# The way up of two MLPs as seven block products in place of eight, in chunks of 512 features

## The chip, the cores and the metric

The kernel runs on one core of a Trainium2 chip. The metric is device time in microseconds (us). The engines are named as the profile names them: PE is TensorE (matmuls), PEld its weight loads, DVE is VectorE, ACT is ScalarE, POOL is GpSimd, SP issues DMAs. SBUF is the working memory, PSUM the memory that matmuls write.

## What is computed

A two-layer block (attention in layer 0, a gated recurrence in layer 1) is followed by a second block. Each of the two layers ends with the same MLP on 1024 tokens of 1024 features, with 4096 hidden features. This is all that the change touches:

```python
def rms_norm(x, g):
    xf = x.astype(jnp.float32)
    y = xf * lax.rsqrt(jnp.mean(xf * xf, axis=-1, keepdims=True) + EPS) * g.astype(jnp.float32)
    return y.astype(x.dtype)

def squared_relu_mlp(h, w_up, w_down):
    return jnp.square(jax.nn.relu(h @ w_up)) @ w_down
...
    for l in range(DEPTH):
...
        x = x + jnp.concatenate([mixed, mo], axis=-1) @ w_out[l]
        x = x + squared_relu_mlp(rms_norm(x, mlp_norm[l]), w_up[l], w_down[l])
```

## The kernel before

All tensors lie with features on the 128 partitions and 1024 tokens along the free side, so X is 8 tiles of 128x1024. To keep f32 precision with fast matmuls, every operand is split into a rounded part and a rest (hi and lo, type fp32r), and a product is three matmuls: hi by hi, hi by lo, lo by hi. A "job" (`job_part`, L604) makes one 128x1024 tile of output: for each of 8 blocks of 128 in the depth and each half of 512 tokens, three matmuls of 128x128 by 128x512 into one of two PSUM buffers of G, 48 matmuls in all.

An MLP (`mlp` on each engine) runs in 4 chunks of 1024 hidden features, first 8 jobs of the way up (`up`), then 8 of the way down (`down`). SP loads 512 KB of weights for each job; POOL splits them (`split`, L495: a cast to whi, then a subtraction to wlo, both 128x1024), two jobs ahead. After an up job, ACT takes the ReLU out of PSUM into T (L1598) and squares it into Uhi (L1600); DVE squares T in place (L2280) and subtracts to Ulo (L2283). After a down job, DVE multiplies by r2, the squared inverse of the norm (L2294), and adds to X (L2297). The norm's scale is thus applied after the way down, off the way of the first up jobs; r2 is made while the second pair of up jobs runs (`sum_squares` on PE, a square root on ACT at L1607, a reciprocal on DVE at L2302).

Ahead of an MLP stands `wo_mem`, 8 short jobs of 24 matmuls. DVE adds each to X (L2243); ACT scales the tile to Hhi (L1585) and squares it (L1589); DVE makes Hlo (L2232) and adds up the squares (L2238). Behind the MLP the last 8 down jobs are followed by the same steps for the next stage (`add_last_and_split`). Every engine works through its own queue in program order; semaphores tie the queues together. A PE job waits for its weights (w_split), for the last reader of its PSUM buffer (evac) and, block by block, for its operand.

## Time and profile before

| | us |
|---|---|
| median of 3 runs | 3522.73 (3520.83 to 3523.55) |
| span of the profiled execution | 3520.9 |
| PE busy in it | 3467.0 |
| DVE, ACT, POOL busy in it | 1796.6, 998.0, 1037.0 |

The span is the time from the first to the last instruction of the one profiled execution; no time of its own is listed for that execution beside the span, and the median of the runs is 1.8 us above it. Busy times say how full an engine is; which engine sets the end is read from the chain of waits, and how far two engines hinder each other from the single instructions in order of time.

### The profile page before, as it was taken

How to read it: one execution, taken by the hardware profiler on the slowest of the kernel's cores; microseconds unless marked ns; L12 is line 12 of the kernel's file. 1: busy time of each engine (PE TensorE's matmuls, PEld its weight loads, DVE VectorE, ACT ScalarE, POOL GpSimd, SP SyncE). 2: the span in 40 equal slices, each digit the busy share in tenths (PEclk: the TensorE clock that was granted, in tenths of full speed). 3: DMA queues.
4: the chain of work that ended last, by engine and by line, in shares of the span. 5: the costliest groups of instructions: out<-in, count | busy, mean ns of one | idle time of the engine just before them, and what ended most of it. 6: DMA issues, size and time to landing. Idle time of an engine off the chain costs nothing.

```text
span 3520.9 us, 44242 instructions
## 1 busy us (share of the span) xinstructions
PE 3467.0 (98%) x16410; PEld 2865.6 (81%) x16410; DVE 1796.6 (51%) x1968; ACT 998.0 (28%) x1604; POOL 1037.0 (29%) x576
## 2 busy tenths in 40 slices
PE   8999999999999999999999999999999999999999
PEld 7778888888888887777888888888788888877887
DVE  6666653543434356885253343435746446454454
ACT  6457751201010115764120101012433233202011
POOL 1120112333333330023333333333345344323340
PEclk9999999999999999999999999999999999999999
DMA  5010012111111112111211111111211111211241
GB/s 208 26 35 17 24 67 72 48 51 51 48 48 48 48 48 105 48 45 61 78 55 48 48 48 48 48 48 51 95 61 42 59 60 42 64 45 54 95 142 74
DMA packets 58873, 211.05 MB, mean 60 GB/s; under 512 B 6769, under 2 KB 11377, under 8 KB 56977
## 3 DMA queue, kind: packets, MB, share of 16 engines
q1 hardware_dynamic: 48144, 165.04, 14.1%
q10 hardware_dynamic: 10624, 44.63, 3.5%
q8 instruction: 64, 1.05, 0.1%
q14 instruction: 41, 0.33, 0.0%
HBM read 186.32 MB, written 22.02 MB: 59 GB/s over the span
## 4 chain that ended last, share of the span: by engine, by line
PE 93%; DVE 4%; ACT 1%; issue 1%; DMA 0%; ACTq 0%; DVEq 0%; POOL 0%; SPq 0%; POOLq 0%
PE G L616 75%; PE G L1228 2%; PE G L856 2%; PE AUX L918 2%; PE AUX L1107 2%; PE AUX L1009 2%; PE AUX L908 1%; PE G L739 1%; PE AUX L898 1%; PE AUX L785 1%; PE AUX L1189 1%; PE AUX L766 0%; PE AUX L1153 0%; PE AUX L1147 0%; PE G L679 0%
## 5 line engine op out<-in xcount | busy, mean ns | idle before, releaser
L616 PE MATMUL G<-Hhi,whi 128*128 128x512 f32 x2576 | 1031.6, 400 | 7.4 <-DVE Hlo L2251 2.8
L616 PE MATMUL G<-Hhi,wlo 128*128 128x512 f32 x2576 | 1004.8, 390 | 0.0
L616 PE MATMUL G<-Hlo,whi 128*128 128x512 f32 x2576 | 1004.5, 390 | 0.0
L500 POOL CAST whi<-wraw 128x1024 fp32r<-128x1024 f32 (+1 forms) x255 | 272.8, 1070 | 2261.1 <-PE G L616 1098.1
L502 POOL TENSOR_TENSOR wlo<-wraw,whi 128x1024 fp32r<-128x1024 f32 (+1 forms) x255 | 629.9, 2470 | 20.4
L616 PEld LDWEIGHTS G<-Hhi,whi 128*128 128x128 f32 x2576 | 484.5, 188 | 114.8 <-issue 7.6
L616 PEld LDWEIGHTS G<-Hlo,whi 128*128 128x128 f32 x2576 | 484.5, 188 | 103.0 <-issue 6.2
L616 PEld LDWEIGHTS G<-Hhi,wlo 128*128 128x128 f32 x2576 | 483.9, 188 | 101.5
L616 PE MATMUL G<-Ulo,whi 128*128 128x512 f32 x1024 | 398.8, 389 | 0.0
L616 PE MATMUL G<-Uhi,wlo 128*128 128x512 f32 x1024 | 398.7, 389 | 0.0
L616 PE MATMUL G<-Uhi,whi 128*128 128x512 f32 x1024 | 398.7, 389 | 0.0
L2280 DVE TENSOR_TENSOR T<-T 128x1024 f32<-128x1024 f32 x64 | 155.6, 2431 | 441.5 <-ACT Uhi L1600 441.5
L1598 ACT ACTIVATE T<-G 128x1024 f32<-128x1024 f32 x64 | 65.8, 1029 | 1058.3 <-PE G L616 1058.3
L616 PEld LDWEIGHTS G<-Ulo,whi 128*128 128x128 f32 x1024 | 192.3, 188 | 39.9
L616 PEld LDWEIGHTS G<-Uhi,wlo 128*128 128x128 f32 x1024 | 192.2, 188 | 39.9
L616 PEld LDWEIGHTS G<-Uhi,whi 128*128 128x128 f32 x1024 | 192.2, 188 | 39.9
L2294 DVE TENSOR_TENSOR T<-G,r 128x1024 f32<-128x1024 f32 x48 | 58.8, 1225 | 287.1 <-PE G L616 287.1
L2297 DVE TENSOR_TENSOR X<-T,X 128x1024 f32 x48 | 160.5, 3343 | 7.4 <-DVE T L2294 5.7
L555 POOL TENSOR_TENSOR dq<-gq,dec 128x1024 f32<-128x1024 f32 x32 | 81.3, 2541 | 91.7 <-PE AUX L1107 86.7
L918 PE MATMUL AUX<-vals,probsT 128*128 128x64 f32 x704 | 96.8, 273 | 0.0
L918 PEld LDWEIGHTS AUX<-vals,probsT 128*128 128x128 f32 x704 | 92.9, 200 | 0.1
L2283 DVE TENSOR_TENSOR Ulo<-T,Uhi 128x1024 f32 (+1 forms) x64 | 78.4, 1225 | 9.9 <-DVE T L2280 9.8
(399 smaller groups left out, 4755.7 us busy)
## 6 DMA issues: line engine op xcount, KB each, us to landing
wraw<-wjobs SPq DMA_DIRECT2D x276, 512.0 KB, 3.2
mw_raw<-wjobs SPq DMA_DIRECT2D x16, 512.0 KB, 4.8
scratch<-X ACTq DMA_DIRECT2D x2, 4096.0 KB, 13.4
gate_tiles<-gate_st ACTq DMA_DIRECT2D x16, 512.0 KB, 3.9
T<-gate_tiles ACTq DMA_DIRECT2D x16, 512.0 KB, 3.4
X<-xT SPq DMA_DIRECT2D x2, 2048.0 KB, 11.7
X<-xT ACTq DMA_DIRECT2D x4, 1024.0 KB, 4.8
X<-scratch ACTq DMA_DIRECT2D x4, 1024.0 KB, 4.9
```

The costliest lines, as they stand in the source:

```text
L500: pool.tensor_copy(whi[:, par, 0:kt], wraw[:, par, 0:kt]).then_inc(w_hi, 1)
L502: pool.tensor_tensor(wlo[:, par, 0:kt], wraw[:, par, 0:kt], whi[:, par, 0:kt], ALU.subtract)\
L555: pool.tensor_tensor(dq[:], gq[:], decs[step % 2][:], ALU.mult).then_inc(g_dq, 1)
L616: mm = pe.matmul(G[:, par if psum is None else psum, cols], w[:, par, k, :], x[:, k, cols], start=(i == 0 and j == 0), stop=(i == kt - 1 a ...
L856: mm = pe.matmul(G[:, par, cols], w[:, par, k, :], x[:, k, cols], start=(k == 0 and j == 0), stop=(k == KT - 1 and j == 2))
L918: mm = pe.matmul(AUX[:, 3, h * HD:(h + 1) * HD], probsT[:, v % 2, t * P:(t + 1) * P], vals[:, k0 + t, p // 2 * HD:(p // 2 + 1) * HD], star ...
L1009: mm = pe.matmul(AUX[:, 2 * g + c, :], lw[:, par, 2 * dr + g, :], xc[par][:, c * 512:(c + 1) * 512], start=True, stop=True)
L1107: mm = pe.matmul(AUX[:, b // 4, (b % 4) * P:(b % 4 + 1) * P], k[:, cols], q[:, cols], start=True, stop=True)
L1228: mm = pe.matmul(G[:, t % 2, half * 512:(half + 1) * 512], x[:, k, tokens], w[half][:, k, :], start=(k == 0 and j == 0), stop=(k == KT - 1 ...
L2280: dve.tensor_tensor(T[:, par, :], T[:, par, :], T[:, par, :], ALU.mult).then_inc(up_sq, 1)
L2283: dve.tensor_tensor(Ulo[:, m, :].rearrange("p a n -> p (a n)"), T[:, par, :], Uhi[:, m, :].rearrange("p a n -> p (a n)"), ALU.subtract).th ...
L2297: dve.tensor_tensor(xm, T[:, par, :], xm, ALU.add).then_inc(evac["dve"], 1)
```

## The change

Only the way up changes its arithmetic. For each 256 features and all 1024 tokens (a "unit") the weights are taken as 2x2 blocks a11, a12, a21, a22 of 128 features by 512 depth, and the normalized input as 2x2 blocks of 512 depth by 512 tokens. Strassen's scheme in Winograd's form makes the four output blocks from seven block products: four sums of weight blocks (for each unit), four sums of input blocks (t1 to t4, once for each MLP), and sums of products. A product is 4 blocks of depth by 3 matmuls of 512 columns, 12 in all. A chunk is 512 features: two units, then 8 down jobs of 24 matmuls. There are 8 chunks in each MLP.

On PE, products 0, 2, 4 and 6 of a unit add up in one PSUM bank, 1 and 5 in another, 3 in a third; ACT copies a bank to SBUF after products 0, 1 and 2, and PE waits for these copies (m_x) ahead of products 2 and 4. Weights lie in three slots of 512 columns (in the first products also in two more): when product n is done, ACT casts the weights of product n+3 to the slot's hi part (`ahead`, `high`), then POOL subtracts to its lo part (`low`), and PE waits for that (m_lo). Of the four weight sums, DVE makes the first two for the next unit (`early_sums`: in the first unit of a chunk after the second block, for the next chunk in the way down), POOL makes the other two between its lows. DVE finishes each output block: a sum out of PSUM, ReLU times the inverse norm, squared in place, and the rest of the split (`finish`, behind a square on ACT). The norm's scale now goes in there (rstd_u, inverted in two halves inside the first unit), and the two operations after a down job become one (`add_down`).

In the stage ahead of the MLP the tiles of X come in pairs (0, 4, 1, 5, ...), and DVE and ACT make from each pair the pieces of the seven input operands. The loops of the MLPs are written out, with no loop instructions. Some tiles move in SBUF, and some semaphores are merged. The diff, cut to its core (the lines that it takes out stand in the kernel above):

```diff
--- before.py
+++ after.py
...
+def use_of(l, c, h, j):
+    return l * MLP_USES + c * CHUNK_USES + (h * PRODUCTS + j if h < 2 else 2 * PRODUCTS + j)
...
+def slot_of(n):
+    n %= MLP_USES
+    return (3, 4, 2)[n % 3] if n < PRODUCTS else (n - 5) % 3
...
+                        sp.wait_ge(m_sum, (l * 16 + u) * 4)
+                        sp.wait_ge(m_lo, use_of(l, (u - 1) // 2, (u - 1) % 2, 4) + 1)
+                    load_three(l, u)
...
+            def low(n, raw):
+                pool.wait_ge(m_hi, n + 1)
+                pool.tensor_tensor(slot_lo[slot_of(n)][:], raw, slot_hi[slot_of(n)][:], ALU.subtract).then_inc(m_lo, 1)
...
+            def early_sums(l):
+                pool.wait_ge(up_in[0], l * 16 * 32 + 32)
+                a11, a12, a21, a22 = raw_parts(0)
+                pool.tensor_tensor(s1_sum[:], a21, a22, ALU.add).then_inc(m_sum, 1)
+                pool.tensor_tensor(a21, a11, a21, ALU.subtract).then_inc(m_sum, 1)
+            def unit_lows(l, c, h):
+                u = 2 * c + h
+                n, sums = use_of(l, c, h, 0), (l * 16 + u) * 4
+                a11, a12, a21, a22 = raw_parts(u)
+                low(n, a11)
+                pool.wait_ge(m_lo, n + 1)
+                pool.wait_ge(m_sum, sums + 2)
+                pool.tensor_tensor(a11, s1_sum[:], a11, ALU.subtract).then_inc(m_sum, 1)
+                low(n + 1, s1_sum[:])
+                pool.wait_ge(m_sum, sums + 3)
+                low(n + 2, a11)
+                low(n + 3, a12)
+                pool.wait_ge(m_lo, n + 4)
+                pool.tensor_tensor(a12, a11, a12, ALU.subtract).then_inc(m_sum, 1)
+                low(n + 4, a21)
+                pool.wait_ge(m_sum, sums + 4)
+                low(n + 5, a12)
+                low(n + 6, a22)
...
+                def product(c, h, j, bank, start):
+                    n, unit = use_of(l, c, h, j), (l * CHUNKS + c) * 2 + h
+                    hi, lo = operands[j]
+                    pe.wait_ge(m_lo, n + 1)
+                    for k in range(4):
+                        if c == 0 and h == 0:
+                            pe.wait_ge(h_ready, ready_of(l, OPERANDS[j], k))
+                        w = slice(k * P, (k + 1) * P)
+                        for i, (a, x) in enumerate(((slot_hi, hi), (slot_hi, lo), (slot_lo, hi))):
+                            mm = pe.matmul(AUX[:, bank, :], a[slot_of(n)][:, w], x[:, k, :], start=(start and k == 0 and i == 0),
+                                           stop=(k == 3 and i == 2), skip_group_check=not start)
+                    mm.then_inc(m_used, 1)
...
+                def unit(c, h):
+                    u = (l * CHUNKS + c) * 2 + h
+                    a = 3 * h
+                    if u >= 2:
+                        pe.wait_ge(m_exit, relu_of(u - 2, 3))
+                    product(c, h, 0, a, True)
+                    if u:
+                        pe.wait_ge(m_exit, read_of(u - 1, 2))
+                    product(c, h, 1, 1, True)
+                    pe.wait_ge(m_x, 3 * u + 1)
+                    product(c, h, 2, a, False)
+                    if c == 0 and h == 0:
+                        sums_of_residual()
+                    product(c, h, 3, 2, True)
+                    pe.wait_ge(m_x, 3 * u + 3)
+                    product(c, h, 4, a, False)
+                    product(c, h, 5, 1, False)
+                    pe.wait_ge(m_exit, read_of(u, 1))
+                    product(c, h, 6, a, False)
...
                 def down(c):
+                    u = (l * CHUNKS + c) * 2
+                    for m in range(KT):
+                        n, e = use_of(l, c, 2, m), (l * CHUNKS + c) * KT + m
+                        pe.wait_ge(m_lo, n + 1)
...
+                        halves = (slice(HALF, S), slice(0, HALF))
+                        for ks, cols in itertools.product(((0, 1), (2, 3)) if m == 0 else ((0, 1, 2, 3),), halves):
+                            for k in ks:
+                                if m == 0:
+                                    pe.wait_ge(m_ul, 4 * (u + k // 2) + 3 + (cols.start == 0))
+                                w = slice(k * P, (k + 1) * P)
+                                for i, (a, x) in enumerate(((slot_hi, u_hi), (slot_hi, u_lo), (slot_lo, u_hi))):
+                                    mm = pe.matmul(G[:, m % 2, cols], a[slot_of(n)][:, w], x[k][:, cols], start=(k == 0 and i == 0),
+                                                   stop=(k == 3 and i == 2))
+                        mm.then_inc(m_used, 1)
...
+                def ahead(n):
+                    n += 3
+                    if n < (l + 1) * MLP_USES:
+                        if (f := freed_by(n)) is not None:
+                            act.wait_ge(m_used, f + 1)
+                        else:
+                            act.wait_ge(job_done, START["gla" if l else "lru"])
+                        high(n)
...
+                for i, m in enumerate(PAIRED):
+                    k = m % 4
+                    act.wait_ge(evac["dve"], 3 + BASE[f"wo_mem{l}"]["dve"] + i)
+                    gain = vcol("mlp_norm", 8 * l + m)
+                    x0, x1 = X[:, m, 0:HALF], X[:, m, HALF:S]
...
+                    if i >= 2:
+                        act.wait_ge(norm_s["acc"], KT * r + i - 1)
+                    act.activation(T[:, i % 2, :], X[:, m, :], ACT.Square).then_inc(norm_s["sq"], 1)
+                    if i == 4:
+                        high(n0)
+                        high(n0 + 1)
...
+                    copies = ((T[:, 0, 0:HALF], 3 * h, 1), (T[:, 1, HALF:S], 1, 2), (T[:, 0, HALF:S], 3 * h, 3))
+                    for j in range(PRODUCTS):
+                        n = use_of(l, c, h, j)
+                        if j < 3:
+                            act.wait_ge(m_used, n + 1)
+                            dst, bank, last = copies[j]
+                            if c == 0 and h == 0:
+                                act.wait_ge(norm_s["acc"], KT * r + KT)
+                            else:
+                                act.wait_ge(m_ul, 4 * (u - 1) + last)
+                            act.copy(dst, AUX[:, bank, :]).then_inc(m_x, 1)
+                        ahead(n)
+                        if c == 0 and h == 0 and j == 2:
+                            act.wait_ge(norm_s["ssq"], r + 1)
+                            act.activation(rstd_u[:], G[:, 0, :], ACT.Sqrt, bias=eps_col, scale=1.0 / D).then_inc(norm_s["r"], 1)
+                        if j >= 3:
+                            act.wait_ge(m_exit, relu_of(u, j - 3))
+                            row, col = int(BLOCKS[j - 3][0]) - 1, int(BLOCKS[j - 3][1]) - 1
+                            cols = slice(col * HALF, (col + 1) * HALF)
+                            act.activation(u_hi[2 * h + row][:, cols], T[:, row, cols], ACT.Square).then_inc(m_uh, 1)
...
+            def add_down(l, c, m):
+                dve.wait_ge(m_used, use_of(l, c, 2, m) + 1)
+                dve.tensor_tensor(X[:, m, :], G[:, m % 2, :], X[:, m, :], ALU.add).then_inc(m_out, 1)
...
+                    dve.wait_ge(job_done, START[f"wo_mem{l}"] + i + 1)
+                    dve.tensor_tensor(X[:, m, :], G[:, i % 2, :], X[:, m, :], ALU.add).then_inc(evac["dve"], 1)
+                    dve.wait_ge(evac["dve"], 3 + BASE[f"wo_mem{l}"]["dve"] + i)
+                    if m < 4:
+                        dve.wait_ge(h_act, high_of(l, "b12", k))
+                        dve.scalar_tensor_tensor(t1_sum[:, k, :], x0, gain, b12_t3[:, k, :], ALU.mult, ALU.subtract).then_inc(h_sums, 1)
+                        dve.wait_ge(h_act, high_of(l, "b11", k))
+                        dve.scalar_tensor_tensor(b11[1][:, k, :], x0, gain, b11[0][:, k, :], ALU.mult, ALU.subtract)\
+                           .then_inc(h_ready, 1)
+                    else:
+                        dve.wait_ge(h_sums, sum_of(l, "t1", k))
+                        dve.scalar_tensor_tensor(t2_sum[:, k, :], x1, gain, t1_sum[:, k, :], ALU.mult, ALU.add).then_inc(h_sums, 1)
+                        dve.scalar_tensor_tensor(b12_t3[:, k, :], x1, gain, b12_t3[:, k, :], ALU.mult, ALU.subtract).then_inc(h_sums, 1)
+                        dve.wait_ge(h_act, high_of(l, "t1", k))
+                        dve.wait_ge(h_sums, sum_of(l, "t2", k))
+                        dve.tensor_tensor(t1[1][:, k, :], t1_sum[:, k, :], t1[0][:, k, :], ALU.subtract).then_inc(h_ready, 1)
+                        dve.scalar_tensor_tensor(t4_sum[:, k, :], x0, gain, t2_sum[:, k, :], ALU.mult, ALU.subtract).then_inc(h_sums, 1)
+                        dve.wait_ge(h_act, high_of(l, "t2", k))
+                        dve.wait_ge(h_sums, sum_of(l, "t4", k))
+                        dve.tensor_tensor(t2[1][:, k, :], t2_sum[:, k, :], t2[0][:, k, :], ALU.subtract).then_inc(h_ready, 1)
+                        dve.wait_ge(h_act, high_of(l, "b21", k))
+                        dve.scalar_tensor_tensor(b21[1][:, k, :], x0, gain, b21[0][:, k, :], ALU.mult, ALU.subtract)\
+                           .then_inc(h_ready, 1)
+                        dve.wait_ge(h_act, high_of(l, "t3", k))
+                        dve.tensor_tensor(t3[1][:, k, :], b12_t3[:, k, :], t3[0][:, k, :], ALU.subtract).then_inc(h_ready, 1)
...
+                dve.wait_ge(h_act, high_of(l, "t4", 0))
+                dve.tensor_tensor(t4[1][:], t4_sum[:], t4[0][:], ALU.subtract).then_inc(h_ready, 4)
+                dve.wait_ge(h_ready, ready_of(l, "t4", 0))
+                for k in range(4):
+                    dve.scalar_tensor_tensor(b22[1][:, k, :], X[:, k + 4, HALF:S], vcol("mlp_norm", 8 * l + k + 4), b22[0][:, k, :],
+                                             ALU.mult, ALU.subtract).then_inc(h_ready, 1)
...
+                def invert(half):
+                    part = rstd_u[:, half * HALF:(half + 1) * HALF]
+                    dve.wait_ge(norm_s["r"], var)
+                    chain.link(dve.reciprocal(part, part))
...
+                def early_sums(u):
+                    a11, a12, a21, a22 = raw_parts(u)
+                    dve.wait_ge(up_in[0], (l * 16 + u + 1) * 32)
+                    dve.wait_ge(m_lo, use_of(l, (u - 1) // 2, (u - 1) % 2, 1) + 1)
+                    dve.tensor_tensor(s1_sum[:], a21, a22, ALU.add).then_inc(m_sum, 1)
+                    dve.tensor_tensor(a21, a11, a21, ALU.subtract).then_inc(m_sum, 1)
...
+                    def relu(i, src):
+                        dst, _, cols = block(i)
+                        ins = dve.scalar_tensor_tensor(dst, src, 0.0, rstd_u[:, cols], ALU.max, ALU.mult)
+                        ins.then_inc(m_exit, 1)
+                    def finish(i):
+                        t, k, cols = block(i)
+                        dve.wait_ge(m_uh, 4 * u + i + 1)
+                        chain.link(dve.tensor_tensor(t, t, t, ALU.mult))
+                        dve.tensor_tensor(u_lo[k][:, cols], t, u_hi[k][:, cols], ALU.subtract).then_inc(m_ul, 1)
...
+                    dve.wait_ge(m_used, use_of(l, c, h, 3) + 1)
+                    dve.wait_ge(m_x, 3 * u + 1)
+                    dve.tensor_tensor(t11, AUX[:, 2, :], t11, ALU.add).then_inc(m_exit, 1)
+                    if first:
+                        invert(0)
+                    dve.wait_ge(m_exit, read_of(u, 0))
+                    relu(0, t11)
+                    dve.wait_ge(m_used, use_of(l, c, h, 4) + 1)
+                    dve.wait_ge(m_x, 3 * u + 2)
+                    dve.tensor_tensor(t22, AUX[:, 3 * h, :], t22, ALU.subtract).then_inc(m_exit, 1)
+                    if first:
+                        invert(1)
+                    dve.wait_ge(m_exit, read_of(u, 1))
+                    relu(1, t22)
+                    finish(0)
+                    if h == 0:
+                        early_sums(2 * c + 1)
+                    dve.wait_ge(m_used, use_of(l, c, h, 5) + 1)
+                    dve.wait_ge(m_x, 3 * u + 3)
+                    dve.tensor_tensor(t12, t12, AUX[:, 1, :], ALU.subtract).then_inc(m_exit, 1)
+                    dve.wait_ge(m_exit, read_of(u, 2))
+                    relu(2, t12)
+                    finish(1)
+                    dve.wait_ge(m_used, use_of(l, c, h, 6) + 1)
+                    relu(3, AUX[:, 3 * h, :])
+                    finish(2)
+                    finish(3)
+                for c in range(CHUNKS):
+                    unit(c, 0)
+                    unit(c, 1)
+                    if c + 1 < CHUNKS:
+                        for m in range(KT):
+                            if m == 3:
+                                early_sums(2 * c + 2)
+                            add_down(l, c, m)
...
```

## Rows read from the trace of the kernel before

**Rows 1.** The page: busy time of each engine; then the chain by engine.
```profile
PE 3467.0 (98%) x16410; PEld 2865.6 (81%) x16410; DVE 1796.6 (51%) x1968; ACT 998.0 (28%) x1604; POOL 1037.0 (29%) x576
...
PE 93%; DVE 4%; ACT 1%; issue 1%; DMA 0%; ACTq 0%; DVEq 0%; POOL 0%; SPq 0%; POOLq 0%
```

**Rows 2.** The chain in order of time: start, length, what, number of instructions.
```profile
198.75 5.45 PE G L856 x24
...
512.19 130.86 PE G L616 x576
...
644.77 685.49 PE G L616 x3024
...
1795.16 685.78 PE G L616 x3024
```

**Rows 3.** Busy time by stretch, rest of the first MLP: length, engines (instructions), clock.
```profile
644.80:1330.20 685.40, 685.40 (x3025) 567.59 (x3024) 286.24 (x144) 82.48 (x79) 216.14 (x127) 1.00 0.15 51
```

**Rows 4.** POOL and DVE in order of time in an MLP: start, length, engine, instruction.
```profile
700.51 2.41 POOL L502 TENSOR_TENSOR wlo<-wraw,whi 128x1024 fp32r<-128x1024 f32 x1
...
701.57 2.42 DVE L2280 TENSOR_TENSOR T<-T 128x1024 f32<-128x1024 f32 x1 [7.09 <-ACT Uhi L1600]
704.15 1.23 DVE L2283 TENSOR_TENSOR Ulo<-T,Uhi 128x1024 f32 x1 [0.15 <-DVE T L2280]
...
656.84 1.22 DVE L2304 TENSOR_TENSOR r<-r 128x1024 f32<-128x1024 f32 x1
...
656.99 3.32 POOL L502 TENSOR_TENSOR wlo<-wraw,whi 128x1024 fp32r<-128x1024 f32 x1
```

**Rows 5.** The same ahead of the MLP, one wo_mem job: POOL, DVE.
```profile
599.69 0.61 POOL L500 CAST whi<-wraw 128x512 fp32r<-128x512 f32 x1 [3.45 <-issue]
600.38 1.29 POOL L502 TENSOR_TENSOR wlo<-wraw,whi 128x512 fp32r<-128x512 f32 x1
...
599.64 1.22 DVE L2243 TENSOR_TENSOR X<-G,X 128x1024 f32<-128x1024 f32 x1 [1.18 <-PE G L616]
600.78 1.98 DVE L2232 SCALAR_TENSOR_TENSOR Hlo<-X,vecs,Hhi 128x1024 fp32r<-128x1024 f32 x1
602.68 1.21 DVE L2238 TENSOR_TENSOR acc_late<-acc_late,T 128x1024 f32<-128x1024 f32 x1
```

**Rows 6.** Groups by line and shape, 512 columns: busy, mean ns, idle before.
```profile
L502 POOL TENSOR_TENSOR wlo<-wraw,whi 128x512 fp32r<-128x512 f32 x16 | 20.6, 1290 | 1.3
...
L2125 DVE TENSOR_TENSOR Q<-Q,cos 128x512 f32<-128x512 f32 x8 | 5.5, 692 | 0.3
...
L2644 DVE TENSOR_TENSOR y<-G,xt 128x512 f32<-128x512 f32 x8 | 5.5, 692 | 14.4 <-PE G L1228 14.4
...
L2654 DVE SCALAR_TENSOR_TENSOR yn<-Y,ln_mv,ln_row 128x512 f32<-128x512 f32 x8 | 6.0, 752 | 0.3
...
L1486 ACT CAST QS<-rotating 64x512 fp32r<-64x512 f32 x32 | 19.8, 618 | 12.4 <-DVE rotating L2126 12.0
...
L1770 ACT COPY results<-AUX 128x512 f32<-128x512 f32 x16 | 8.6, 590 | 96.1 <-PE AUX L1153 96.1
```

**Rows 7.** PE and ACT in order of time: a result handed over, and a start after waiting.
```profile
642.89 0.59 PE L649 MATMUL AUX<-acc_late,cst 128*128 128x512 f32 x1
...
643.09 1.02 ACT L1598 ACTIVATE T<-G 128x1024 f32<-128x1024 f32 x1 [8.61 <-PE G L616]
...
512.19 0.50 PE L616 MATMUL G<-Hhi,whi 128*128 128x512 f32 x1 [0.99 <-POOL wlo L502]
512.53 0.39 PE L616 MATMUL G<-Hlo,whi 128*128 128x512 f32 x1
```

**Rows 8.** The chain again, then groups by line: the norm's sums, the square root's reciprocal.
```profile
643.05 1.72 PE AUX L649 x4
...
L2302 DVE RECIPROCAL r<-r 128x1024 f32<-128x1024 f32 x2 | 13.1, 6553 | 2.4 <-ACT r L1607 2.4
```

**Rows 9.** DMA issues: KB each, median us from issue to landing.
```profile
wraw<-wjobs SPq DMA_DIRECT2D x276, 512.0 KB, 3.2
```

More of the change, by code:

```diff
@@ L31 @@
 EARLY = 6
+SPLITS = 2 + MEM_HEADS
 KV = 4
@@ L56 @@
     PHASES += [(f"wo_mixed{_l}", 8, "dve"), (f"wo_mem{_l}", 8, "dve")]
-    for _c in range(4):
-        PHASES += [(f"up{_l}{_c}", 8, "act"), (f"down{_l}{_c}", 8, "dve")]
 PHASES += [("gla", 4 * HEAD_JOBS, "dve"), ("pool", 8, "dve"), ("gate_b", 8, "dve"),
@@ new lines, in around_mlp @@
+            def around_mlp(l, first, after):
+                loads(first, START[f"wo_mem{l}"] // 2, w_split)
+                sp.wait_ge(job_done, START[f"wo_mixed{l}"] + 3)
+                load_three(l, 0)
+                load_second(l, 0)
+                loads(START[f"wo_mem{l}"] // 2, after // 2, w_split)
+                load_units(l)
+                sp.wait_ge(m_lo, use_of(l, CHUNKS - 1, 1, 6) + 1)
+            around_mlp(0, START["q"] // 2 + 6, START["lru"])
+            around_mlp(1, START["lru"] // 2, START["gla"])
@@ L482, in _ @@
+            loads(START["gla"] // 2, N_JOBS // 2 - 1, w_split)
             sp.wait_ge(job_done, START["out"])
@@ L997, in mlp @@
+                for c in range(CHUNKS):
+                    unit(c, 0)
+                    unit(c, 1)
                     down(c)
@@ new lines, in mlp @@
+                for c in range(CHUNKS):
+                    unit(c, 0)
+                    unit(c, 1)
+                    if c + 1 < CHUNKS:
+                        for j in range(KT):
+                            ahead(use_of(l, c, 2, j))
+                    else:
+                        norm(lambda j: ahead(use_of(l, CHUNKS - 1, 2, j)))
+                    if l and c == 0:
+                        act.wait_ge(tables, 48)
+                        act.copy(alow_s[:, :, 0:RANK], alow_raw[:]).then_inc(a_w, 1)
@@ new lines, in mlp @@
+                for c in range(CHUNKS):
+                    unit(c, 0)
+                    unit(c, 1)
+                    if c + 1 < CHUNKS:
+                        for m in range(KT):
+                            if m == 3:
+                                early_sums(2 * c + 2)
+                            add_down(l, c, m)
+                    if l and c == 0:
+                        dve.wait_ge(a_w, 1)
+                        dve.tensor_tensor(alow_s[:, :, RANK:2 * RANK], alow_raw[:], alow_s[:, :, 0:RANK], ALU.subtract)\
+                           .then_inc(a_w, 1)
```

442 lines of the change are left out of this document (262 added, 180 removed).

## The prediction

> **What bounds the kernel now.** I read the page first: PE is busy for 98% of the span and holds 93% of the chain that ended last [rows 1]. The chain in order of time shows what that means in the MLPs: 3024 matmuls follow each other for 685.49 us in the first and 685.78 us in the second, with no piece of another engine between them [rows 2]. That is 0.2267 us for one matmul. (The mean durations near 390 ns on the page overlap; only the pace counts.) Ahead of them the 576 matmuls of wo_mixed and wo_mem run at the same pace, 130.86 us [rows 2]. In the rest of the first MLP, 685.4 us, DVE works for 286 us, ACT for 82 and POOL for 216, and the clock is granted in full, 1.00 [rows 3]. So every matmul less is 0.2267 us, as long as the other engines stay out of the way. They have room on average; the question is whether they have it inside a unit.
>
> **What the change removes.** The way up of an MLP has 4 x 8 x 48 = 1536 matmuls; 16 units of 7 products of 12 have 1344. Both MLPs lose 384 matmuls of the same shape: 384 x 0.2267 = 87.1 us. The way down keeps its 1536. The multiplication by r2 goes too, but it lies beside PE now and gives nothing.
>
> **What it adds to the other engines.** A product is 12 x 0.2267 = 2.72 us, a unit 19.04, a down job 5.44, a chunk 81.6. For 512 columns the rows give: a POOL subtraction 1.29, a DVE operation 0.69 (from PSUM or from SBUF), with scalar_tensor_tensor 0.75, an ACT cast 0.62 and an ACT copy from PSUM 0.59 [rows 6]. A unit asks POOL for 9 operations (seven lows, two sums), 11.6 us; DVE for 15, in the first unit of a chunk for 17 (two sums), 11 to 12 us; ACT for 14, 8.5 us. Each fits into 19.04.
>
> But DVE and POOL exclude each other. POOL's subtraction runs from 700.51 to 702.92; T times T on DVE, begun at 701.57, ends at 703.99, 1.07 after it, and takes 2.42 where the next one, with POOL idle, takes 1.23. The other way round, a POOL subtraction begun beside a DVE operation that ends at 658.06 takes 3.32 in place of 2.41 [rows 4]. Beside POOL's cast the sum from PSUM still takes 1.22 [rows 5]. So a DVE operation with two SBUF inputs waits until POOL's instruction is over, and POOL waits for it; one with an input in PSUM goes on. In a unit 11 of 15 DVE operations (three ReLUs, eight in the splits) have two SBUF inputs, and the two sums. At about 0.55 us held (half of 1.07) the 13 are 7.2 us; with POOL's 11.6 that is 18.8 of 19.04 us.
>
> The Trainium skill, in Advanced Engine Details and Errata, section VectorE Performance Modes, says that GpSimd and "2p Vector instructions will interfere/block eachother" and lists no 2-port mode for tensor_tensor; by that rule these operations would not wait. Rows 4 show that they do, so I go by the rows, and the page's case is the first rival.
>
> **A chunk, laid out by hand.** Hand-overs cost 0.04 us, PE's result is there 0.2 us after the next product's start [rows 7], a DVE operation that waits for the one before it starts 0.15 later [rows 4]. Let time 0 be the start of a chunk, with the first three weights ready. Products 3 to 6 of the first unit are there at 11.1, 13.8, 16.5, 19.2. POOL's low for product 6 (11.8 to 13.1) holds the first ReLU until 13.7. Then DVE has: second sum and ReLU to 15.4; square, behind POOL's low of the next unit, to 17.1; rest 17.9; two early sums 19.1; third sum 19.7; ReLU, behind POOL's sum, 21.0; square, behind a low, 22.75; rest, behind another, 24.5; last ReLU 25.1. Two things hang on this. The weights of the second unit's product 1 need the early sums, a POOL sum and a low behind that: 22.2, where PE wants them at 21.76. And ACT, in order, can only copy the second unit's product 0 after the square behind the last ReLU: 26.4, where product 2 should have started at 24.5. Together PE is 2.1 us late.
>
> At the end of the second unit the same queue meets the way down. Product 6 ends at 40.2. The first down job has 12 matmuls on the first unit's features, to 42.9; then it needs the third block's rest, which DVE reaches, again behind three lows, at 44.85: 1.95 us late. The fourth is ready in time. A start after a wait costs some 0.1 us more (0.34 to the second matmul in place of 0.227 [rows 7]), four times. In the 43.5 us of the way down everything catches up. I take 4.5 us a chunk: 16 x 4.5 = 72 us. Ends: with no blocking the same layout loses 0.5 a chunk, 8 us; if I misjudge each of seven meetings with POOL by 0.3 us it is 2.4 or 6.6, 38 to 106 us.
>
> **The start of each MLP.** In wo_mem a job is 5.44 us. DVE now makes for the eight tiles: 8 sums to X (1.22, rows 5), four times 0.75 + 0.75 + 1.21, four times 4 x 0.75 + 3 x 0.69 + 1.21, and waits in the even tiles for ACT's first piece and square, about 1.7 each: 9.8 + 10.8 + 25.1 + 6.8 = 52.5 us, from 5.6 to 58.1, without POOL. POOL holds the port for six splits of 1.9 [rows 5] and five sums and lows of 1.29, 17.9 us; the sums from PSUM and the waits cover a third, so 12 us more: 70. Product 2 of the first unit needs the last of these (the sum of squares, since T must be free) and a copy, 70.6, where PE would be at 43.5 + 5.4 = 49. That is 21 us, part of it already waited for in wo_mem, where jobs wait for their PSUM buffer. Ends: 10 with no blocking, 28 with all of it. Then the two halves of the reciprocal, 6.55 / 2 = 3.3 each [rows 8], stand in DVE's queue inside the first unit, and the early sums behind them: 4 of 6.6 us reach PE (0 to 6.6). The sum of the norm on PE costs 1.72 as before [rows 8]. So 25 us for each MLP, 50 in all, ends 20 and 69.
>
> **At nothing:** the unit's loads (768 KB; 512 KB land in 3.2 us [rows 9], so some 5, with 6 us from the free buffer at 8.2 to the first cast; without that cover a unit waits for what is over). SP's queue has no other load in front of them that is not due earlier. The loops written out: PE ran 3024 matmuls at one pace with loops, so there is nothing to gain; lost, at most some us. The end of the MLP: DVE has a sum, a rest and a sum of squares, 3 x 1.22 [rows 5], and POOL's 1.29 in 5.44 us; it fits, and if the two weight splits there (2.41 [rows 4] and a cast, 3.5 us each) push it back, the next stage needs the last tile only 42 matmuls, 9.5 us, after its job; 0 to 3 us for both.
>
> **The sum**, against the profile's span: 3520.9 - 87.1 + 72 + 50 = 3555.8, and with the 1.8 us by which the median of the runs stands above the span, 3558 us. DVE's lateness eats the gain and a little more.
>
> **Rivals.** (1) Not slower: the port does not hold DVE, or the meetings fall into its idle places. Then a chunk loses 0.5 us and a start 10 plus 2.5: 3522.7 - 87.1 + 8 + 25 = 3469 us. For it: each engine alone fits, and a few tenths of shift decide each meeting. Against it: rows 4, where each DVE operation that met POOL waited. It decides where POOL's share of the 11 us after product 4 falls under about one operation. 0.27, with places between it and my forecast counted to the nearer.
> (2) Slower still: the lateness feeds itself. ACT casts product n+3's weights behind the square of the block before, so every late ReLU delays POOL's next low, and a unit takes the time of DVE and POOL in series: 12 + 1.5 of gaps + 11.6 = 25 us, 6 over 19.04. With 32 units 192 us: 3522.7 - 87.1 + 192 + 50 = 3678. It decides once a low arrives later than its product in every unit; in my layout only one of seven does, because three weights lie ready. 0.08.
> (3) The written-out loops starve PE of instructions, so that the fewer matmuls run slower. Price: a tenth of the pace in the 5760 matmuls written out, 5760 x 0.0227 = 131, so 3522.7 - 87.1 + 131 + 50 = 3617. Against it: the attention of layer 0 is written out, and its 24 matmuls of L856 take 5.45 us, the same pace [rows 2]. 0.04.
>
> **Chances.** My forecast has 0.61, with a range of its own: from the lower ends 3522.7 - 87.1 + 38 + 20 = 3494, from the upper 3522.7 - 87.1 + 106 + 69 = 3611. With the first rival the range is 3465 to 3605; what is left out are the second rival and the edges. This kernel's time can be told from no change beyond about 0.2%, 7 us. Faster: 0.27 and a small part (0.06) of my own case, 0.33. Same 0.09. Slower 0.58.
>
> **What would show it.** In the trace after: matmuls at 0.2267 us within a product (else rival 3); PE waiting ahead of product 2 of every second unit of a chunk for ACT's copy, and in the first down job for DVE's rest, 1.5 to 2.5 us each; no wait inside the first unit; DVE squares and rests with means of 1.0 to 1.4 us where 0.69 is free; 20 us between the last wo_mem job's place and product 2, with DVE without a gap there. If the DVE means stay near 0.7, the port was misread and rival 1 holds; if PE waits for POOL's lows in every unit, rival 2. The forecast fails most easily at the count of meetings in a chunk: 1 us there is 16 us of time.

## The result: slower by 14 us, and the profile after

| | before | after |
|---|---|---|
| median of 5 runs each | 3521.08 us | 3535.01 us (3533.92 to 3536.58) |
| ratio, 95% interval | | 1.0041 (1.0029 to 1.0052) |
| span of the profiled execution | 3520.9 us | 3534.8 us |
| forecast | | 3558 us (3465 to 3605) |

The sign is the forecast one and the time lies in the range, but of 35 us (3555.8 against 3520.9) only 14 came. First the page: busy time and the number of instructions (compare the page's line in [rows 1]).

```profile
PE 3409.7 (96%) x16026; PEld 2796.7 (79%) x16026; DVE 1992.8 (56%) x2446; ACT 1221.5 (35%) x2094; POOL 1174.2 (33%) x740
```

PE has the 384 instructions less, and its share fell from 98 to 96%: most of what was saved came back as time in which PE stands still. The chain of waits in order of time (start, us, what) shows where; in [rows 2] one MLP was a single piece.

```profile
1848.15 41.12 PE G L1256 x180
1889.27 13.62 PE AUX L1206 x60
1904.33 1.71 DVE T L2664
1909.94 1.72 DVE T L2664
1911.68 1.67 DVE u_lo L2665
1915.14 8.47 PE AUX L1206 x36
1925.05 1.71 DVE T L2664
1933.06 41.14 PE G L1256 x180
...
2017.99 41.12 PE G L1256 x180
```

From one way down to the next it is 1933.06 - 1848.15 = 84.91 us, then 84.93; the matmuls alone want 81.6. So a chunk loses 3.3 us, and 16 chunks 53. The pieces of PE keep the pace of before (13.62 us for 60 matmuls, 0.227 each). Between them stand DVE's squares and a rest, 1.7 us each. The list of PE's waits (us in total, times, longest) names the same places:

```profile
PE AUX L1206 <- ACT T L1930: 22.1, 16, 4.6
PE G L1256 <- DVE u_lo L2665: 20.9, 16, 1.3
PE AUX L1206 <- POOL slot_lo L705: 11.4, 16, 4.0
PE G L838 <- DVE X L2569: 8.5, 4, 3.4
PE AUX L1206 <- DVE b_lo L2575: 5.9, 2, 3.6
```

L1930 is ACT's copy ahead of product 2, L2665 the rest that the first down job needs, slot_lo the weights of product 1: in each chunk one wait of each, all in or behind the second unit (in the first chunk of an MLP, L1930's stands in the first unit). The last two lines, and the longest of the first and third, belong to the start of an MLP.

Now one chunk in single instructions (start, us, engine, line, operation, tiles; in brackets the idle time before it). First DVE and then POOL behind product 4 of a first unit:

```profile
1904.24 1.78 DVE L2664 TENSOR_TENSOR T<-T 128x512 f32<-128x512 f32 x1
1906.06 0.69 DVE L2665 TENSOR_TENSOR u_lo<-T,u_hi 128x512 fp32r<-128x512 f32 x1
1906.67 0.69 DVE L2644 TENSOR_TENSOR s_sum<-raw_up,raw_down 128x512 f32<-128x512 f32 x1
1907.27 0.69 DVE L2645 TENSOR_TENSOR raw_up<-raw_up 128x512 f32<-128x512 f32 x1
1907.87 0.68 DVE L2688 TENSOR_TENSOR T<-T,AUX 128x512 f32<-128x512 f32 x1
1908.59 1.35 DVE L2658 SCALAR_TENSOR_TENSOR T<-T,rstd_u 128x512 f32<-128x512 f32 x1
1909.87 1.78 DVE L2664 TENSOR_TENSOR T<-T 128x512 f32<-128x512 f32 x1
1911.68 1.67 DVE L2665 TENSOR_TENSOR u_lo<-T,u_hi 128x512 fp32r<-128x512 f32 x1
1913.27 0.68 DVE L2658 SCALAR_TENSOR_TENSOR T<-AUX,rstd_u 128x512 f32<-128x512 f32 x1
...
1903.98 1.50 POOL L705 TENSOR_TENSOR slot_lo<-raw_up,slot_hi 128x512 fp32r<-128x512 f32 x1 [1.80 <-ACT slot_hi L1878]
1908.10 1.29 POOL L721 TENSOR_TENSOR raw_up<-s_sum,raw_up 128x512 f32<-128x512 f32 x1 [2.63 <-DVE raw_up L2645]
1909.35 1.74 POOL L705 TENSOR_TENSOR slot_lo<-s_sum,slot_hi 128x512 fp32r<-128x512 f32 x1
1911.26 1.54 POOL L705 TENSOR_TENSOR slot_lo<-raw_up,slot_hi 128x512 fp32r<-128x512 f32 x1 [0.16 <-ACT slot_hi L1878]
```

The square at 1904.24 met POOL's low (to 1905.48) and ended 0.54 after it; the ReLU at 1908.59 met POOL's sum (to 1909.39), 0.55 after; the square at 1909.87 and the rest at 1911.68 met the next two lows. The two sums at 1906.67 and 1907.27 met nobody: 0.69 each, begun 0.60 apart. The third sum at 1907.87, with an input in PSUM, ran beside POOL's sum and still took 0.68. The last ReLU is ready at 1913.95. ACT, and PE behind it:

```profile
1913.98 0.63 ACT L1939 ACTIVATE u_hi<-T 128x512 fp32r<-128x512 f32 x1 [2.87 <-DVE T L2658]
1914.52 0.57 ACT L1930 COPY T<-AUX 128x512 f32<-128x512 f32 x1
...
1889.11 0.39 PE L1206 MATMUL AUX<-b_hi,slot_hi 128*128 128x512 f32 x1
...
1911.24 0.47 PE L1206 MATMUL AUX<-t_hi,slot_hi 128*128 128x512 f32 x1 [0.21 <-POOL slot_lo L705]
...
1915.14 0.50 PE L1206 MATMUL AUX<-t_hi,slot_hi 128*128 128x512 f32 x1 [0.93 <-ACT T L1930]
1915.48 0.40 PE L1206 MATMUL AUX<-t_lo,slot_hi 128*128 128x512 f32 x1
...
1933.06 0.50 PE L1256 MATMUL G<-u_hi,slot_hi 128*128 128x512 f32 x1 [1.30 <-DVE u_lo L2665]
```

The chunk's first matmul starts at 1889.11 (the chain's 1889.27 is the end of the one before it; matmuls overlap in the records). Against the pace, product 1 starts 0.37 us late (1911.24 against 1889.11 + 8 x 2.72), product 2 another 1.18, the matmuls of the down job that need the second unit another 1.60, and the restart behind them costs 0.18: 3.3 us. The 1.18 and the 1.60 hold restarts of 0.09 and 0.13.

The start of an MLP holds the rest. PE at the first matmul of wo_mem, at product 2 of the first unit and at the first matmul of the way down:

```profile
578.05 0.39 PE L838 MATMUL G<-MOhi,whi 128*128 128x512 f32 x1
...
644.79 0.79 PE L1206 MATMUL AUX<-t_hi,slot_hi 128*128 128x512 f32 x1 [4.64 <-ACT T L1930]
...
686.83 0.39 PE L1256 MATMUL G<-u_hi,slot_hi 128*128 128x512 f32 x1
```

From the first to the last it is 108.8 us (in the second MLP 108.2; in other runs whose starts have the same instructions 108.2 to 109.6). Matmuls alone would take 43.5 + 38.1 + 1.7 = 83.3; a steady chunk loses 1.6 by that place. So a start costs about 23.6 us, both 47. Together: -87.1 + 53 + 47 = 13, and 13.9 stands between the two spans.

### The profile page after: what moved, and what is told of

Same layout as the page of the kernel before. It is cut to its first block and busy times, and to the rows that moved or that the text cites. A ratio compares the mean times of both kernels' runs of the same rounds, so it can differ in the third digit from the quotient of the medians.

```text
span 3534.8 us, 43061 instructions
## 1 busy us (share of the span) xinstructions
PE 3409.7 (96%) x16026; PEld 2796.7 (79%) x16026; DVE 1992.8 (56%) x2446; ACT 1221.5 (35%) x2094; POOL 1174.2 (33%) x740
## 5 line engine op out<-in xcount | busy, mean ns | idle before, releaser
L838 PE MATMUL G<-Hhi,whi 128*128 128x512 f32 x1552 | 632.1, 407 | 7.3 <-DVE Hlo L2608 2.8
L838 PE MATMUL G<-Hhi,wlo 128*128 128x512 f32 x1552 | 606.0, 390 | 0.0
L838 PE MATMUL G<-Hlo,whi 128*128 128x512 f32 x1552 | 605.9, 390 | 0.0
L1256 PE MATMUL G<-u_hi,slot_hi 128*128 128x512 f32 x1024 | 400.3, 391 | 20.9 <-DVE u_lo L2665 20.9
L1256 PE MATMUL G<-u_lo,slot_hi 128*128 128x512 f32 x1024 | 398.7, 389 | 0.0
L1256 PE MATMUL G<-u_hi,slot_lo 128*128 128x512 f32 x1024 | 398.5, 389 | 0.0
L672 POOL TENSOR_TENSOR wlo<-wraw,whi 128x1024 fp32r<-128x1024 f32 (+1 forms) x123 | 309.0, 2512 | 9.9
L705 POOL TENSOR_TENSOR slot_lo<-raw_up,slot_hi 128x512 fp32r<-128x512 f32 x164 | 218.5, 1336 | 259.5 <-ACT slot_hi L1878 258.7
L1206 PE MATMUL AUX<-t_hi,slot_hi 128*128 128x512 f32 x512 | 207.2, 405 | 35.3 <-ACT T L1930 22.1
L1206 PE MATMUL AUX<-t_lo,slot_hi 128*128 128x512 f32 x512 | 203.3, 397 | 0.0
```

Of the source, the lines that this page charges most:

```text
L672: pool.tensor_tensor(wlo[:, par, 0:kt], wraw[:, par, 0:kt], whi[:, par, 0:kt], ALU.subtract)\
L705: pool.tensor_tensor(slot_lo[slot_of(n)][:], raw, slot_hi[slot_of(n)][:], ALU.subtract).then_inc(m_lo, 1)
L838: mm = pe.matmul(G[:, par if psum is None else psum, cols], w[:, par, k, :], x[:, k, cols], start=(i == 0 and j == 0), stop=(i == kt - 1 a ...
L1206: mm = pe.matmul(AUX[:, bank, :], a[slot_of(n)][:, w], x[:, k, :], start=(start and k == 0 and i == 0), stop=(k == 3 and i == 2), skip_gro ...
L1256: mm = pe.matmul(G[:, m % 2, cols], a[slot_of(n)][:, w], x[k][:, cols], start=(k == 0 and i == 0), stop=(k == 3 and i == 2))
```

## Experiments

Each is set against 3535.01 us. The kernel before ran again beside each group, with medians of 3521.0 to 3521.2 against 3521.08, so the groups can be compared.

**The saving by itself.** Kernel before, 7 of 8 depth blocks in the way up:

```diff
-    job(..., (norm_s["lo"], tiles_before(f"nmlp{l}")))
+    job(..., (norm_s["lo"], tiles_before(f"nmlp{l}")), kt=KT - 1)
```

> The kernel before, with one of the eight blocks of 128 in the depth left out of every job of the way up: 384 matmuls fewer, as many as the change saves, and nothing else changed (that eighth of the sum is left out). If a matmul less is worth its place in the pace, 384 x 0.2267 us, it takes 87 us less than before, 3434 us. If other engines or the loads already stand near the matmuls in the MLPs, it takes less than 70 us off.

3434.6 us, 86.6 less than before (ratio 0.975, 0.9735 to 0.9765). The matmuls are worth their pace; what the change loses is its own.

**The three waits of a chunk, one by one.** ACT's copy ahead of the square (`bank_copy` is the copy with its waits):

```diff
...
                     for j in range(PRODUCTS):
+                        if j == 0 and h:
+                            continue
...
                         ahead(n)
+                        if j == 6 and not h:
+                            bank_copy(u + 1, 0, False, T[:, 0, 0:HALF], 3, 1)
+                            ahead(n + 1)
                         if j >= 3:
                             act.wait_ge(m_exit, relu_of(u, j - 3))
```

> The changed kernel, with one step of ACT's queue moved: the copy of product 0 of a chunk's second unit (and the weight cast behind it) goes ahead of the square behind the first unit's last ReLU. My theory is that PE waits ahead of product 2 only because this copy stands behind that square. Then that wait (0.93 us of idle and about 0.3 us of restart in each of 14 chunks; the first chunk of an MLP waits there for something else) goes, and the time falls by 14 x 1.2 = 17 us to 3518 (12 to 22 less). Rival: DVE's lateness only moves on to the next point (product 3's weights, or the way down); then it falls by 0 to 5 us, and the wait in the first down job grows by what was saved.

3517.93 us, 17.1 less. The chain gives 83.70 us a chunk, and the list of PE's waits keeps the copy's line only twice, in the starts (9.3 us). Nothing grew in its place: the wait for DVE's rest stays at 20.9 us in 16 times.

The first two down jobs interleaved:

```diff
-    for m in range(KT):
+    parts = [(0, (0, 1)), (1, (0, 1)), (0, (2, 3)), (1, (2, 3))] + [(m, (0, 1, 2, 3)) for m in range(2, KT)]
+    for m, ks in parts:
...
```

> The changed kernel, with the first two down jobs of a chunk interleaved on PE: the parts of both that need only the first unit's features go first, so that the third block's rest is needed 2.7 us later. My theory: the wait in the first down job (1.30 us of idle and about 0.3 of restart, 16 times) goes, 16 x 1.6 = 26 us, 3509 (20 to 28 less). Rival: the lateness stands in the queue of DVE and meets PE at the next point (the buffers of the down jobs, or the next chunk's weights), then it falls by under 10 us.

3507.13 us, 27.9 less; 83.3 a chunk, the wait for u_lo is gone from the list, and no other took its place.

DVE's early sums two operations earlier:

```diff
-    finish(0)
     if h == 0:
         early_sums(2 * c + 1)
+    finish(0)
```

> The changed kernel, with DVE's two early weight sums of a chunk's first unit moved ahead of the square and the rest of its first block, two operations earlier. My theory: PE waits ahead of the second unit's product 1 (0.21 us and some 0.3 us of restart in a chunk) only because these sums come late; this goes, 16 x 0.5 = 8 us less, 3527 (3 to 11 less), and product 2's wait grows by what it no longer hides if it is bound by ACT's queue alone: then nothing is gained, 0 to 2 us.

3514.71 us, 20.3 less, where I expected 8. Product 1 is in time, as expected; but product 2's wait is gone too. DVE in the same place of a chunk whose first matmul starts at 1961.61:

```profile
1976.74 1.78 DVE L2644 TENSOR_TENSOR s_sum<-raw_up,raw_down 128x512 f32<-128x512 f32 x1
...
1982.06 1.07 DVE L2658 SCALAR_TENSOR_TENSOR T<-T,rstd_u 128x512 f32<-128x512 f32 x1
1983.05 0.68 DVE L2664 TENSOR_TENSOR T<-T 128x512 f32<-128x512 f32 x1
1983.76 0.69 DVE L2665 TENSOR_TENSOR u_lo<-T,u_hi 128x512 fp32r<-128x512 f32 x1
1984.37 0.68 DVE L2658 SCALAR_TENSOR_TENSOR T<-AUX,rstd_u 128x512 f32<-128x512 f32 x1
```

The sum now pays for the meeting that the square paid for (1.78), but POOL's sum and low run 1.3 and 1.0 us earlier, and the square and rest at 1983 meet nobody. The last ReLU is ready 23.4 us into the chunk in place of 24.8. My expectation moved the sums and left the meetings where they were.

**All three together.**

> The changed kernel with the three moves together: ACT's copy ahead of the square, the first two down jobs interleaved, DVE's early sums ahead of the first block's square. Each alone took 85 us a chunk to 83.7, 83.3 and 83.6. The first and the last overlap: with the early sums first, PE no longer waits ahead of product 2 in most chunks. My theory: a chunk comes down to 81.6 to 82.0 us, so 16 x 1.62 for the down jobs and 16 x 1.3 to 1.7 for the rest less than the changed kernel, 47 to 53 us, 3485 us, 36 below the kernel before: the chunk's loss was the order of three queues at the meetings of DVE and POOL, not their work. Rival: DVE and POOL together are the bound of a chunk, and what is saved at one place comes back at another; then it is no better than the best single move by more than 10 us, 3497 or more.

3482.76 us, ratio 0.9889 (0.9873 to 0.9904) to the kernel before: 38 us faster than it, 52 than the changed kernel. Its chain has no wait left in a chunk, 38.1 + 43.52 = 81.6 us:

```profile
1899.10 43.52 PE G L1257 x192
1942.62 38.11 PE AUX L1206 x168
1980.73 43.52 PE G L1257 x192
```

Over both MLPs DVE's squares still take 0.99 us on average there, its rests 1.06 (1.15 and 0.94 in the changed kernel). DVE is held about as often as before (126 squares, rests and early sums in place of 108); PE no longer depends on the operations that are.

**Is it POOL's hold?** POOL's lows on half the columns from the second chunk on, and POOL copying in place of subtracting:

```diff
-    pool.tensor_tensor(slot_lo[...][:], raw, slot_hi[...][:], ALU.subtract)
+    width = 256 if n % MLP_USES >= CHUNK_USES else 512
+    pool.tensor_tensor(slot_lo[...][:, 0:width], raw[:, 0:width], slot_hi[...][:, 0:width], ALU.subtract)
```

and

```diff
-    pool.tensor_tensor(slot_lo[...][:], raw, slot_hi[...][:], ALU.subtract)
+    pool.tensor_copy(slot_lo[...][:], raw)
```

> The changed kernel with POOL's subtractions for the weights' lo parts on 256 of 512 columns from the second chunk of each MLP on (the rest of those weights is left out): 15 of POOL's 18 operations beside the units take half as long, DVE's and ACT's work and every queue's order are as before. Theory: DVE's squares and rests wait for POOL's instruction to end, and so make PE late; then the squares' mean falls from 1.15 us to near 0.85, a chunk loses 0.5 us or less in place of 3.3, 14 x 2.8 = 39 us less, 3496 (3490 to 3505). Rival: the waits are the order of the queues and DVE's own 0.6 us an operation; then only the wait for POOL's own low ahead of product 1 goes (0.5 x 14 = 7 us), 3528, and the down job still waits over 1 us for DVE.

> The changed kernel with POOL copying the raw weights to the lo parts in place of subtracting (wrong lo parts): a POOL instruction with one input, of about 0.61 us as the casts of the kernel before, as long as the half subtractions of the run beside it. If an instruction with one input holds DVE as one with two does, both runs give the same means of DVE's squares and rests and nearly the same time (this one in 16 chunks in place of 14, some 5 us less). If one input does not hold DVE, the squares' mean is 0.70 to 0.75, and a chunk loses nothing: 3482.

3493.3 us with half the columns, 3484.74 with copies; 82.0 and 81.85 us a chunk. Groups of DVE and POOL in a stretch of the second MLP, 1880 to 2400, first with half columns, then with copies (count, busy us, mean ns, idle time before):

```profile
L2666 DVE TENSOR_TENSOR T<-T 128x512 f32<-128x512 f32 x56 | 43.3, 773 | 0.0
L706 POOL TENSOR_TENSOR slot_lo<-raw_up,slot_hi 128x256 fp32r<-128x256 f32 x71 | 55.4, 781 | 133.7 <-ACT slot_hi L1880 133.7
```

```profile
L2664 DVE TENSOR_TENSOR T<-T 128x512 f32<-128x512 f32 x55 | 41.7, 758 | 0.0
L705 POOL CAST slot_lo<-raw_up 128x512 fp32r<-128x512 f32 x70 | 45.5, 650 | 142.0 <-ACT slot_hi L1878 142.0
```

With DVE's own work and every queue's order unchanged, shorter POOL instructions take the loss away, so the rival (order of the queues and DVE's own time alone) falls. The run with the three moves took it away by order, with the long instructions: the loss needs both, the hold and an order in which PE depends on what is held. (Shorter lows are also ready sooner themselves, but in a chunk PE waited only for the one ahead of product 1.) The squares' mean fell further than the 0.85 I had worked out, as fewer of them meet POOL at all: 34 of 128 are held in place of 62. The time of the run with copies lies near the 3482 that I expected if one input did not hold DVE, so the time does not decide that; the single instructions do. An instruction with one input holds DVE as one with two does, here in the run with copies:

```profile
1871.38 1.11 DVE L2658 SCALAR_TENSOR_TENSOR T<-T,rstd_u 128x512 f32<-128x512 f32 x1
...
1871.34 0.61 POOL L705 CAST slot_lo<-raw_up 128x512 fp32r<-128x512 f32 x1 [1.56 <-ACT slot_hi L1878]
```

The cast ends at 1871.95, the ReLU 0.54 after it, as behind a subtraction. From 1890 to 2400 each operation with two SBUF inputs that began beside a cast ended 0.54 to 0.55 after it; casts are short, so each hold costs less.

**All four sums by POOL.**

```diff
 unit_lows(l, c, h)
+if h == 0:
+    early_sums(l, 2 * c + 1)
```

(on POOL, and for the next chunk's first unit behind the fourth low of the way down; DVE's calls go.)

> The changed kernel with all four weight sums by POOL (undoes one part of the change): DVE has two operations less in the first unit of a chunk and two less in the way down, POOL four more in a chunk. By my layout POOL has both sums of the next unit done 16.8 us into the first unit, its low for product 1 at 20.7, ahead of the 21.76 where PE wants it; so the wait ahead of product 1 goes, and DVE, 1.4 us shorter, lets product 2 start in time too: 1.3 us a chunk, 16 x 1.3 = 20 us less, 3515 (3505 to 3527). Rival: POOL's two more operations hold DVE's squares as long as they save, or POOL's lows come late in every chunk: then it is as slow as the changed kernel or slower, 3535 to 3560.

3521.16 us, 13.9 less, of which 6.8 come in the two starts (105.3 and 104.9 us to the way down) and about 0.4 in a chunk, where I expected 1.3. Product 1 is in time (POOL's line falls from 11.4 us to 2.0), but product 2 waits as before, 23.0 us in 18 times: POOL's two sums stand ahead of its low for the next unit, which now falls on DVE's first rest and holds it for 1.66 us in place of 0.69. DVE's third sum starts 18.65 us into the chunk, where it started at 18.76 with two operations more. Both theories are half right: work that was moved off one of two engines that hold each other came back as a hold.

**The start of an MLP.** Two terms of it, each left out of the changed kernel:

```diff
-    dve.tensor_tensor(acc_late[:], acc_late[:], T[:, i % 2, :], ALU.add).then_inc(norm_s["acc"], 1)
+    dve.nop().then_inc(norm_s["acc"], 1)
...
-    chain.link(dve.reciprocal(part, part))
+    chain.link(dve.nop())
```

> The changed kernel without DVE's seven additions of squares ahead of each MLP (the norm's sum is left out), 7 x 1.25 = 8.7 us of DVE's queue in the stage of wo_mem. Theory: DVE is overloaded there and everything in the start waits for its queue; then each MLP starts 8 to 10 us earlier, 16 to 20 us in all, 3517. Rival: ACT's queue (pieces, squares, copies) is as long; then the waits only change their releaser, and under 6 us are gained, 3530.

> The changed kernel without the two reciprocals of 3.3 us in the first unit of each MLP (the inverse is left out). I predicted that 4 of their 6.6 us reach PE, through the early sums behind them in DVE's queue: 8 us less, 3527 (and 1 to 2 us more for each wait that brings the half clock with it). Rival: they are covered, DVE waits for PE's products there anyway: 0 to 2 us.

3520.09 us without the sums, 14.9 less; 3523.23 without the reciprocals, 11.8 less. From wo_mem's first matmul to the way down it is 101.1 and 101.4 us without the sums (7.3 saved of DVE's 8.7), 104.4 and 103.0 without the reciprocals (4.4 and 5.2 of 6.6). So most of what DVE's queue is spared reaches PE: it is what the start waits for.

In these starts the granted clock falls, which I had not foreseen. Stretches of the changed kernel (window, length, PE busy and instructions, clock granted as a share of full, DMA share, GB/s):

```profile
617.40:620.80 3.40, 3.40 (x10) 0.51 0.43 154
634.50:637.80 3.30, 3.30 (x9) 0.51 0.00 0
644.80:648.20 3.40, 3.40 (x8) 0.50 0.00 0
668.90:672.20 3.30, 3.27 (x8) 0.52 0.00 0
...
1933.00:1936.40 3.40, 3.34 (x14) 1.00 0.00 0
...
601.80:605.20 3.40, 3.39 (x15) 1.00 0.48 154
```

1.2 GHz in place of 2.4, each time right behind a wait of PE of 2.3 to 4.6 us; behind the wait of 1.3 us in a chunk (1933.0), and one of 1.84 us in wo_mem (601.8), the clock stays full. Matmuls of no use in two of the four waits:

```diff
+    def filler(bank, count):
+        for i in range(count):
+            pe.matmul(AUX[:, bank, :], b11[0][:, i % 4, 0:P], b11[0][:, i % 4, :], start=True, stop=True)
...
+                    if c == 0 and h == 1:
+                        filler(2, 13)
                     product(c, h, 1, 1, True)
+                    if c == 0 and h == 0:
+                        filler(3, 16)
                     pe.wait_ge(m_x, 3 * u + 1)
```

> The changed kernel with matmuls of no use in two of the four waits at the start of each MLP: 16 ahead of product 2 of the first unit (3.6 of 4.6 us waited) and 13 ahead of product 1 of the second unit (2.9 of 4.0). They write a bank that nothing reads. In the changed kernel the matmuls behind these waits run at 0.42 us in place of 0.227 for about 3.4 us, 1.5 us lost each time. If PE's idle time brings that low clock, it stays away behind both, 4 x 1.5 = 6 us less, 3529. If the low clock has another cause, the time stays, and the matmuls behind the waits still run at 0.42.

3531.69 us, 3.3 less than the changed kernel; the intervals to the kernel before overlap (1.0021 to 1.0046 against 1.0029 to 1.0052). Behind both waits the clock is now full:

```profile
641.30:645.00 3.70, 3.70 (x15) 1.00 0.00 0
...
665.20:668.00 2.80, 2.80 (x13) 1.00 0.00 0
```

So the idle time brings the low clock, but taking it away behind two waits is worth 1.5 and 0.8 us a start (107.3 and 107.4 us to the way down in place of 108.8 and 108.2, little more than starts differ between runs), not the 3 that the matmuls lose there: of what PE gains it then waits 0.7 and 1.4 us for DVE, whose queue sets the next places (655.0 and 662.1). Most of what the slow matmuls lost was hidden. The low clock behind the other two waits of a start was left as it is.

**A start with less for DVE.** The three moves, and for the norm:

```diff
-    act.activation(T[:, i % 2, :], X[:, m, :], ACT.Square).then_inc(norm_s["sq"], 1)
+    act.activation(sq_r[i % 2][:], X[:, m, :], ACT.Square).then_inc(norm_s["sq"], 1)
...
+    mm = pe.matmul(AUX[:, 2 + c, :], ones_r[:], sq_r[i % 2][:, c * 512:(c + 1) * 512], start=i == 0, stop=i == KT - 1)
...
     if first:
+        dve.wait_ge(m_sum, l * 64 + 4)
+        early_sums(1)
         invert(0)
...
```

> The run with the three moves (3483 us), and the start of each MLP eased: the squares for the norm are rounded to fp32r and summed by PE, 16 matmuls of 0.227 in place of 1.72 us of f32 ones and DVE's eight operations, and DVE makes the second unit's first two weight sums ahead of the reciprocals. Theory: DVE's queue is what the start waits for, then each MLP starts some 9 us earlier for the sums, 3 for the reciprocals and 3 for half clock, less 1.9 us of matmuls: 13 us, twice, 3457 (3445 to 3468). Rival: another queue (ACT's pieces, POOL's lows) is right behind, then under 10 us are gained, 3473 or more.

3458.64 us, ratio 0.9825 (0.9811 to 0.9838): 62 us faster than the kernel before. From wo_mem to the way down it is 95.8 us in both MLPs, 11.5 to 12.0 less than with the three moves alone. Some 10 us a start remain (95.8 - 83.3, less 1.9 for 16 x 0.227 - 1.72 of new matmuls). The longest wait left, 3.4 us, is PE's ahead of product 6 of the first unit, for DVE's second sum, which stands behind the first reciprocal; that was not followed further.

## Why the prediction went as it did

- **What it removes**, 87.1 us: right; 86.6 by itself.
- **DVE and POOL exclude each other**: right, and with the order of the queues the cause. Squares take 1.15 us on average, rests 0.94, between the 1.0 and 1.4 named and just under it. The section that I weighed against [rows 4] is not the one that bears on it. The Trainium skill, in SBUF — State Buffer, section Who interferes with whom, says that a DVE instruction with two SBUF inputs contends with a GpSimd instruction that reads SBUF. The trace agrees: held until 0.54 to 0.55 us after POOL's end, behind subtractions and casts alike.
- **A chunk, 4.5 us**: this term failed, by its size; it measured 3.3. Every wait stood where the layout has it and no other: product 1, product 2, the first down job, none in the first unit. But the places came earlier than laid out. In us from the chunk's first matmul (1889.11), laid out and measured: second ReLU 15.4 and 15.2, the square behind POOL's low 17.1 and 16.9, sums 19.1 and 18.85, last ReLU 25.1 and 24.8, end of ACT's copy 26.4 and 26.0. I charged each operation its whole duration, 0.69 or 0.75 us on DVE and 0.62 on ACT; on DVE they follow each other at 0.60, or 0.72 where one reads the result of the other, and ACT's copy follows its square at 0.54. That these distances are the reason is read from the trace; no run tested it. For the second unit the layout gives only the third block's rest, at 44.85; it was ready at 43.9, 0.4 of it because PE was there earlier. At product 2, PE was 1.55 us late in place of 2.1, at the down job 1.47 more in place of 1.95, and the restarts behind these two cost 0.31 in place of 0.4. The 2.1 is also more than the layout's own places give: 26.4 against 24.5 is 1.9. 1.2 us by 16 chunks is 19 of the 23 us by which the forecast was too high. PE's two named waits were 0.93 and 1.30 us, under the 1.5 to 2.5 named. The text saw its weakest place in the count of meetings, at 16 us for each us; the count held, and their times failed.
- **The start, 25 us**: nearly right, 23.6. Product 2 started 66.7 us after wo_mem's first matmul (578.05 to 644.79) where 49 was the pace: 17.8 us late, forecast 21: DVE's last sum of squares ended 66.0 us after the first matmul, where 70 was laid out. The reciprocals cost 4.4 and 5.2, forecast 4. The half clock was not foreseen; at two of its four places together it cost 0.8 to 1.5 a start.
- **At nothing**: the loads, SP's queue, the written-out loops and the end of the MLP cost nothing that shows: the terms above leave 1 us of the 13.9 between the spans.
- **Rivals.** (1) fell: POOL does hold DVE. Its other half, meetings that fall where PE doesn't depend on them, is what the three moves made, and they gave 3483 where it had 3469. (2) fell: three weights lie ready, and one product of the fourteen in a chunk waits for POOL. (3) fell: 0.227 us within every piece of a chunk.

Whether the change lost or won hung on the order of instructions in three queues, at places that the layout names.

## What to carry to other kernels

Where two engines hold each other, lay out one period by hand, instruction by instruction, and take the distance of two starts from the trace, not the duration of one: the layout that charged whole durations was 0.4 us late at ACT's copy, a place that is passed 16 times. Then ask for every wait that the layout shows whether another instruction could stand first in that queue; three moves of no cost took a loss of 53 us to nothing, while moving work from one of the two engines to the other gained 14, half of it at the starts. And a slow clock behind a wait can cost less than its matmuls lose, where another engine sets the next place.

## What the hardware showed

- A DVE operation with two inputs in SBUF, begun beside a POOL instruction that reads SBUF, ends 0.54 to 0.55 us (512 columns) after POOL's end; POOL's cast with one input holds it as its subtraction does. DVE operations with an input in PSUM took 0.68 to 0.69 beside POOL too.
- DVE operations of 0.69 us that don't need each other's result start 0.60 us apart; their records overlap.
- In the stretches shown, TensorE's granted clock was 0.50 to 0.52 behind waits of 2.3 to 4.6 us, 1.00 behind waits of 1.3 and 1.84 us, and 1.00 where matmuls of no use filled most of the wait. At the half clock matmuls of 512 columns started 0.43 us apart.
